# Two attention layers on eight cores: Q, K and V projection groups placed inside the attention tile loop, on two rotating PSUM banks

## The chip, the cores and the metric

The kernel runs on all eight NeuronCores of one Trainium2 chip. Each core computes one of the eight batch elements by itself; nothing is exchanged between cores. The metric is the device time, in microseconds, of the slowest core.

## The reference, cut to what matters

The input is a residual stream of 2048 tokens by 2048 channels per batch element. Two layers follow each other: first a forgetting attention (FoX, 16 heads of 128), then a differential attention (8 heads, each with two score maps of 128 and values of 256). Each layer is a projection, a causal attention, a gate, an output projection and a LayerNorm over the residual.

```python
proj = h @ w_in                        # q | k | v | z (FoX also has forget logits)
# FoX, per head: causal scores with a decay c, softmax, times v
s = q @ k.T * scale + c[query] - c[key];  o = softmax(s) @ v
# differential, per head: two maps, one value matrix, an RMS norm per head
a = softmax(s1) - lam * softmax(s2);  o = rms_norm(a @ v) * gain
x = layer_norm(ALPHA * x + (o * silu(z)) @ w_out)
```

## The kernel before, in words

The input x of a layer lies transposed and in bf16 in SBUF (`Xbuf`, 16 blocks of 128 channels by 2048 tokens). `make_layer` builds a layer. It runs eight units; a unit is two heads of FoX or one head (two maps, m = 0 and 1) of the differential layer, that is 256 columns each of Q, K, V and Z. `do_unit` (line 439) has two parts, one behind the other.

First come the four projections. `proj_fm` (line 441) makes Q and K feature by token: per map four groups of 16 matmuls of 512 columns (line 449), evacuated by ScalarE for Q (line 454) and by VectorE for K (line 456). `proj_tm` (line 460) makes V and Z token by feature: eight groups of 32 matmuls of 256 columns (line 469), evacuated by VectorE for V (line 490) and by ScalarE with Silu for Z (line 497). The groups rotate through PSUM banks 0 to 3. The weights lie in three buffers in rotation, each filled by one DMA of 1 MB on GpSimd's queue (`load_w`, line 299); a load waits until the projection that used its buffer is done. After the last unit's Z projection the four parts of w_out are loaded over x (line 505), for the output projection.

Then comes the attention. Query blocks of 128 tokens are taken in pairs I = 0 to 7. For each pair and each map m the loop runs over key blocks j = 0 to 2I+1; each step is a tile, 144 in a unit. A tile has three stages: `qk` (lines 545 and 548) makes the scores of 256 queries by 128 keys in a PSUM bank, with the causal mask or the bias added by small matmuls; `ex` (lines 565 and 570) is ScalarE's exp from PSUM into one of four SBUF buffers; `pv` (line 579) accumulates the two query blocks' products with V in two further banks. The tile at j = 2I+1 has one query block only and is half as wide. The loop (line 665) issues in step t the scores of tile t, the exp of tile t-1 and the accumulation of tile t-2; scores rotate through banks 0 to 2, accumulators have banks 3 to 6, and bank 7 takes transposes.

When a map of a pair is done, `finalize` (line 604) divides by the softmax sums and applies the gate (FoX), or combines the two maps. In the differential layer the rest is put off by a count of steps (`defer`, `tick`): `stage_b` after 3 steps (sum of squares on VectorE, line 644; Ln and Exp on ScalarE, lines 648 and 650), `stage_c` after 6 (scaling on VectorE, line 655; product with the gate on GpSimd, line 659), `emit_transposes` after 10 (line 591). In FoX the transposes come after 6. What is left at the end of a unit is emitted there, before the next unit's projections.

After eight units the epilogue (line 685) does the output projection with w_out in 16 blocks of 64 matmuls (line 705), adds the residual (line 710) and normalises.

Every engine runs its own queue in the order in which the program emits. A program class (`Prog`) keeps track of which regions an operation reads and writes and puts a semaphore wait ahead of an operation where needed; an operation that waits holds up everything behind it on its engine.

Of the kernel before, what the change touches and what calls it, by code (L numbers as in the profile page):

```python
# [14 lines left out]
S = 2048  # L15
# [161 lines left out]
def build_program(layers):  # L177
# [23 lines left out]
    with ExitStack() as st:  # L201
# [84 lines left out]
        def make_layer(li, Xbuf, Xname, Gbuf, Gname, resid_src, resid_reg, out_dst, out_reg, make_next):  # L286
# [52 lines left out]
            ph["slots0"] = [load_w(0), load_w(2048), load_w(4096)]  # L339
# [99 lines left out]
            def do_unit(u, slots):  # L439
                sq, sk, sv = slots  # L440
                def proj_fm(slot, dstT, r_dst, eng):
                    for m in range(2):
                        for tc in range(4):
                            bk = bank_rr["n"] % 4
                            bank_rr["n"] += 1
                            def g(e, m=m, tc=tc, bk=bk):
                                ins = None
                                for kc in range(KC):
                                    ins = e.matmul(pb[bk][:, :], lhsT=W[slot][:, kc, m * 128:(m + 1) * 128],  # L449
                                                   rhs=Xbuf[:, kc, tc * 512:(tc + 1) * 512], start=(kc == 0), stop=(kc == KC - 1))  # L450
                                return ins
                            P.op("pe", g, reads=rW(slot) + rX(Xname, 0, KC, tc * 512, (tc + 1) * 512), writes=rPB(bk))
                            if eng == "act":
                                fn = lambda e, m=m, tc=tc, bk=bk: e.activation(out=dstT[:, m, tc * 512:(tc + 1) * 512], in_=pb[bk][:, :], func=AF.Copy)  # L454
                            else:
                                fn = lambda e, m=m, tc=tc, bk=bk: e.tensor_copy(out=dstT[:, m, tc * 512:(tc + 1) * 512], in_=pb[bk][:, :])  # L456
                            P.op(eng, fn, reads=rPB(bk), writes=r_dst(m, tc * 512, (tc + 1) * 512))
                            tick()

                def proj_tm(slot, evac):  # L460
                    for bp in range(8):
                        bk = bank_rr["n"] % 4
                        bank_rr["n"] += 1
                        def g(e, bp=bp, bk=bk):
                            ins = None
                            for bb in range(2):
                                b = 2 * bp + bb
                                for kc in range(KC):
                                    ins = e.matmul(pb[bk][:, bb * 256:(bb + 1) * 256], lhsT=Xbuf[:, kc, b * 128:(b + 1) * 128],  # L469
                                                   rhs=W[slot][:, kc, :], start=(kc == 0), stop=(kc == KC - 1))  # L470
                            return ins
                        P.op("pe", g, reads=rW(slot) + rX(Xname, 0, KC, bp * 256, (bp + 1) * 256), writes=rPB(bk))
                        evac(bp, bk)
                        tick()

                proj_fm(sq, qT, r_qT, "act")
                sz_slot = load_w(6144 + 256 * u)
                proj_fm(sk, kT, r_kT, "dve")
                nxt = []
                if u + 1 < 8:  # L480
                    nxt.append(load_w(256 * (u + 1)))

# [9 lines left out]
                if u + 1 < 8:  # L492
                    nxt.append(load_w(2048 + 256 * (u + 1)))
# [368 lines left out]
```

How the kernel before makes its waits and increments, by code:

```python
                def body(e):  # L131
                    seen = {}
                    for o in self.q[ename]:
                        for w in o.waits:
                            if w.dkey is not None:
                                k, s, v = "d:" + w.dkey, dsem[w.dkey], w.dval
                            else:
                                k, s, v = w.eng, sem[w.eng], w.cnt
                            if seen.get(k, 0) < v:
                                e.wait_ge(s, v)
                                seen[k] = v
                        if o.fn is None:
                            continue
                        ins = o.fn(e)
                        if o.dkey is not None:
                            ins.then_inc(dsem[o.dkey], 16)
                        elif o.sig:
                            ins.then_inc(sem[ename], 1)
```

## Time and profile before

| what | value |
|---|---|
| median of 2 timed runs | 3802.84 us (3802.73 to 3802.94) |
| profiled execution | 3790.95 us |
| its span (slowest core, core 3) | 3789.4 us |
| spans of the eight cores | 3763.0 to 3789.4 us |
| mean granted TensorE clock of the eight cores | 0.943 to 0.961 |
| TensorE matmuls busy | 3310.6 us, 87% |
| TensorE weight loads busy | 2110.4 us, 56% |
| ScalarE busy | 1206.1 us, 32% |
| VectorE busy | 937.0 us, 25% |
| GpSimd busy | 174.1 us, 5% |

The span is the time from the first to the last instruction of the slowest core; the execution's own time is 1.5 us above it. Busy times are unions over an engine's instructions; matmuls are pipelined, so that one of 256 columns shows a duration of 0.27 us although the next one begins 0.11 us later. The granted clock is given as a share of TensorE's full 2.4 GHz; 0.50 is 1.2 GHz. "Issue" as a reason for idle time means that the profile shows nothing that the engine waited for.

### The profile page before, as it was taken

The page shows a single profiled execution, that of the slowest core. Times are in us where ns is not written, and L with a number is a line of the kernel's source. Part 1 is how long each engine was busy: PE and PEld are TensorE (multiplying, and loading weights), DVE is VectorE, ACT ScalarE, POOL GpSimd, SP SyncE. Part 2 cuts the span into 40 slices and gives each one's busy share as a digit, 9 for nine tenths or more (in the row PEclk, how much of TensorE's full clock was granted, in tenths as well). Part 3 has the DMA queues.
Part 4 walks back from the last instruction along what each step waited for, and adds up shares of the span by engine and source line. Part 5 has one row for each costly group of instructions (what it writes and reads, how often), then busy time and mean ns, then how long its engine had stood idle before and what let it go on. Part 6 is the DMA issues. An engine that isn't in the chain of part 4 may idle for free.

```text
span 3789.4 us, 65118 instructions; the slowest of 8 cores (3763.0 to 3789.4 us)
## 1 busy us (share of the span) xinstructions
PE 3310.6 (87%) x23540; PEld 2110.4 (56%) x23540; DVE 937.0 (25%) x2562; ACT 1206.1 (32%) x2908; POOL 174.1 (5%) x225
## 2 busy tenths in 40 slices
PE   3889698999897989989897988889797979898898
PEld 3565556565555566534465564747475655647443
DVE  1121112121211121245513121222214131312355
ACT  1061334261606060622305132241415050423311
POOL 1000000000000000000001000000001010100000
PEclk5899799999998999989999999999998999999999
DMA  8934934232266531833320110203020201104243
GB/s 100 50 25 19 28 13 34 22 25 24 23 25 22 22 25 12 141 134 123 134 34 13 23 24 12 35 9 37 1 35 12 34 12 23 24 12 77 92 158 142
DMA packets 155494, 171.08 MB, mean 45 GB/s; under 512 B 5520, under 2 KB 140336, under 8 KB 146480
## 3 DMA queue, kind: packets, MB, share of 16 engines
q0 software_dynamic: 140976, 92.41, 29.8%
q1 hardware_dynamic: 14208, 74.51, 5.2%
q8 instruction: 198, 3.24, 0.3%
q14 instruction: 112, 0.92, 0.1%
HBM read 224.19 MB, written 35.12 MB: 68 GB/s over the span
## 4 chain that ended last, share of the span: by engine, by line
PE 78%; issue 8%; ACT 6%; DVE 4%; DMA 3%; DVEq 0%; ACTq 0%; POOL 0%; POOLq 0%; SPq 0%
PE pb L449 24%; PE pb L469 24%; PE pb L705 12%; PE pb L579 11%; PE pb L545 4%; ACT U L565 4%; PE pb L548 2%; DMA U<-x 2%; PE pb L591 1%; DMA W<-w_in 1%; DVE L L644 1%; DVE ov L638 1%; ACT U L570 1%; DVE rin L635 1%; DVE rin L633 1%
## 5 line engine op out<-in xcount | busy, mean ns | idle before, releaser
L579 PE MATMUL pb<-U 128*128 128x129 bf16 (+1 forms) x4352 | 763.1, 258 | 257.9 <-ACT U L570 149.7
L579 PEld LDWEIGHTS pb<-U 128*128 128x128 bf16 x4352 | 343.0, 100 | 538.1 <-issue 473.4
L545 PE MATMUL pb<-U 128*128 128x256 bf16 (+1 forms) x2304 | 627.7, 280 | 0.0
L469 PE MATMUL pb<-W,XA 128*128 128x256 bf16 x4096 | 460.5, 276 | 40.7 <-issue 40.7
L565 ACT ACTIVATE U<-pb,L 128x256 bf16<-128x256 f32 (+1 forms) x1152 | 452.0, 460 | 56.0 <-PE pb L545 25.5
L449 PE MATMUL pb<-XB,W 128*128 128x512 bf16 x2048 | 459.5, 388 | 0.0
L469 PEld LDWEIGHTS pb<-W,XA 128*128 128x128 bf16 x4096 | 405.9, 99 | 95.7 <-issue 42.5
L449 PE MATMUL pb<-XA,W 128*128 128x512 bf16 x2048 | 450.0, 383 | 6.0 <-DMA W<-w_in 6.0
L469 PE MATMUL pb<-W,XB 128*128 128x256 bf16 x4096 | 448.5, 273 | 0.0
L570 ACT ACTIVATE U<-pb 128x256 bf16<-128x256 f32 (+1 forms) x1152 | 394.3, 371 | 126.4 <-PE pb L548 59.6
L469 PEld LDWEIGHTS pb<-W,XB 128*128 128x128 bf16 x4096 | 400.8, 98 | 48.1
L449 PEld LDWEIGHTS pb<-XB,W 128*128 128x128 bf16 x2048 | 204.3, 100 | 252.1 <-issue 21.4
L449 PEld LDWEIGHTS pb<-XA,W 128*128 128x128 bf16 x2048 | 201.4, 99 | 251.6 <-issue 15.6
L497 ACT ACT_TABLE_LOAD x16 | 20.5, 1283 | 958.4 <-PE pb L469 958.4
L456 DVE CAST U<-pb 128x512 bf16<-128x512 f32 x128 | 88.6, 692 | 824.7 <-PE pb L449 824.7
L545 PEld LDWEIGHTS pb<-U 128*128 128x128 bf16 x2304 | 233.9, 102 | 20.9 <-issue 2.3
L705 PE MATMUL pb<-XA,XB 128*128 128x512 bf16 x1024 | 238.2, 396 | 0.2 <-issue 0.2
L705 PE MATMUL pb<-XB,XA 128*128 128x512 bf16 x1024 | 223.3, 382 | 0.0
L454 ACT ACTIVATE U<-pb 128x512 bf16<-128x512 f32 x128 | 76.4, 597 | 440.6 <-PE pb L449 440.6
L490 DVE CAST U<-pb 128x512 bf16<-128x512 f32 x128 | 88.7, 693 | 381.5 <-PE pb L469 381.5
L497 ACT ACTIVATE U<-pb 128x512 bf16<-128x512 f32 x128 | 76.4, 597 | 334.4 <-PE pb L469 334.3
L705 PEld LDWEIGHTS pb<-XA,XB 128*128 128x128 bf16 x1024 | 102.8, 101 | 133.4 <-issue 24.8
(89 smaller groups left out, 1814.2 us busy)
## 6 DMA issues: line engine op xcount, KB each, us to landing
W<-w_in POOLq DMA_DIRECT2D x64, 1024.0 KB, 16.4
U<-x SPq DMA_DIRECT2D x16, 1024.0 KB, 5.4
x1d<-U SPq DMA_DIRECT2D x16, 1024.0 KB, 3.9
U<-x1d SPq DMA_DIRECT2D x16, 1024.0 KB, 4.9
y<-U SPq DMA_DIRECT2D x16, 1024.0 KB, 3.9
U<-x POOLq DMA_DIRECT2D x16, 512.0 KB, 5.7
XA<-w_out POOLq DMA_DIRECT2D x4, 2048.0 KB, 34.2
XB<-w_out POOLq DMA_DIRECT2D x4, 2048.0 KB, 35.0
```

The source lines that it names most:

```text
L449: ins = e.matmul(pb[bk][:, :], lhsT=W[slot][:, kc, m * 128:(m + 1) * 128], rhs=Xbuf[:, kc, tc * 512:(tc + 1) * 512], start=(kc == 0), stop ...
L454: fn = lambda e, m=m, tc=tc, bk=bk: e.activation(out=dstT[:, m, tc * 512:(tc + 1) * 512], in_=pb[bk][:, :], func=AF.Copy)
L456: fn = lambda e, m=m, tc=tc, bk=bk: e.tensor_copy(out=dstT[:, m, tc * 512:(tc + 1) * 512], in_=pb[bk][:, :])
L469: ins = e.matmul(pb[bk][:, bb * 256:(bb + 1) * 256], lhsT=Xbuf[:, kc, b * 128:(b + 1) * 128], rhs=W[slot][:, kc, :], start=(kc == 0), stop ...
L490: P.op("dve", lambda e: e.tensor_copy(out=dst, in_=src), reads=rPB(bk), writes=r_V(2 * bp, 2 * bp + 2))
L497: P.op("act", lambda e: e.activation(out=sz[:, 2 * bp:2 * bp + 2, :], in_=src, func=AF.Silu), reads=rPB(bk), writes=r_sz(2 * bp, 2 * bp + 2))
L545: ins = e.matmul(pb[bank][:, 0:w], lhsT=kT[:, m, j * 128:(j + 1) * 128], rhs=qT[:, m, q0:q0 + w], start=True, stop=(len(extra) == 0))
L548: ins = e.matmul(pb[bank][:, k * 128:(k + 1) * 128], lhsT=ident[:], rhs=rhs, start=False, stop=(n == len(extra) - 1))
L565: P.op("act", lambda e: e.activation(out=Pt[s][:, 0:w], in_=src, func=AF.Exp, bias=bsel[:, m, j, 2 * I:2 * I + 1], scale=SCALE), reads=rPB ...
L570: P.op("act", lambda e: e.activation(out=Pt[s][:, 0:w], in_=src, func=AF.Exp, scale=SCALE), reads=rPB(bank), writes=rU(PT_OFF + s * 256, P ...
L579: P.op("pe", lambda e, k=k, out=out, rhs=rhs, i=i: e.matmul(out, lhsT=Pt[s][:, k * 128:(k + 1) * 128], rhs=rhs, start=(j == 0), stop=(j == ...
L705: ins = e.matmul(pb[p4][:, :], lhsT=Gbuf[:, kc, b * 128:(b + 1) * 128], rhs=Wo[:, kc, p4 * 512:(p4 + 1) * 512], start=(kc == 0), stop=(kc ...
```

## The change

The tile loop becomes two tiles deep. It issues the scores of tile t+1, the exp of tile t and the accumulation of tile t; scores use banks 0 and 1 in turn, accumulators move to banks 2 to 5, and banks 6 and 7 are given in rotation to projection groups and transposes (`rot_bank`).

The projections are cut into groups that are placed around and in that loop. The Z groups of a unit (8 groups of 32 matmuls) run ahead of its loop. Q and K are made in groups of 16 matmuls of 256 columns, for the 256 tokens of one query pair and one map (`group_fm`); the four groups of pair 0 run ahead of the loop, the four of pair I+1 are placed after each quarter of the tiles of pair I. The V groups of the next unit are placed in the second map of the last pair, one after every second tile; the first unit's V groups run at its start. All Q and K evacuations are on VectorE.

The weight loads follow the new order: V of the next unit after the Z groups, Z and Q of the next unit after the last Q and K group, K of the next unit after the last V group. In the last unit w_out is loaded where Z and Q would be, that is after the last Q and K group. In the differential layer the product with the gate moves from GpSimd to VectorE, the deferred stages are at 10, 14 and 20 steps in place of 3, 6 and 10, what is still deferred is emitted before the next pair's combination, and the rest of a unit is emitted in the steps of the next unit's Z groups (each counts six steps).

```diff
-            ph["slots0"] = [load_w(0), load_w(2048), load_w(4096)]
+            wsl = {}
+            def ensure_load(kind, u):
+                col0 = {"q": 0, "k": 2048, "v": 4096, "z": 6144}[kind] + 256 * u
+                wsl[(kind, u)] = load_w(col0)
+            ensure_load("v", 0)
+            ensure_load("z", 0)
+            ensure_load("q", 0)
...
-                bk = 3 + 2 * m + k
+                bk = 2 + 2 * m + k
...
+            rot = {"n": 0}
+            def rot_bank():
+                bk = 6 + rot["n"] % 2
+                rot["n"] += 1
+                return bk
+
+            def group_fm(slot, m, I, dstT, r_dst):
+                bk = rot_bank()
+                t0 = 256 * I
+                def g(e):
+                    ins = None
+                    for kc in range(KC):
+                        ins = e.matmul(pb[bk][:, 0:256], lhsT=W[slot][:, kc, m * 128:(m + 1) * 128],
+                                       rhs=Xbuf[:, kc, t0:t0 + 256], start=(kc == 0), stop=(kc == KC - 1))
+                    return ins
+                P.op("pe", g, reads=rW(slot) + rX(Xname, 0, KC, t0, t0 + 256), writes=rPB(bk))
+                P.op("dve", lambda e: e.tensor_copy(out=dstT[:, m, t0:t0 + 256], in_=pb[bk][:, 0:256]),
+                     reads=rPB(bk), writes=r_dst(m, t0, t0 + 256))
...
+            def load_wout():
+                for q4 in range(4):
+                    P.dma("pool", "wo%d" % q4,
+                          lambda e, q4=q4: e.dma_start(out=Xbuf[:, 4 * q4:4 * q4 + 4, :], in_=wov[:, 4 * q4:4 * q4 + 4, :]),
+                          writes=rX(Xname, 4 * q4, 4 * q4 + 4, 0, S))
...
+            def do_unit(u):
+                if u == 0:
+                    for bp in range(8):
+                        group_tm(wsl[("v", 0)], bp, evac_v)
+                        for _ in range(6):
                             tick()
...
+                    ensure_load("k", 0)
+                for bp in range(8):
+                    group_tm(wsl[("z", u)], bp, evac_z)
+                    for _ in range(6):
...
+                    ensure_load("v", u + 1)
...
+                def qk_group(I, g4):
+                    m = g4 // 2
+                    if g4 % 2 == 0:
+                        group_fm(wsl[("q", u)], m, I, qT, r_qT)
+                    else:
+                        group_fm(wsl[("k", u)], m, I, kT, r_kT)
+                    if I == 7 and g4 == 3:
+                        if u + 1 < 8:
+                            ensure_load("z", u + 1)
+                            ensure_load("q", u + 1)
+                        else:
+                            load_wout()
+
+                for g4 in range(4):
+                    qk_group(0, g4)
...
-                    return I, m, j, s, i0, nblk, t % 3, 0
+                    return I, m, j, s, i0, nblk, t % 2, 0
...
-                    tb_ = 7
+                    tb_ = rot_bank()
...
+                            while deferred:
+                                deferred.pop(0)[1]()
...
-                                    P.op("pool", lambda e, k=k, blk=blk: e.tensor_tensor(out=gt[:, k, :], in0=ov[:, k, :], in1=sz[:, blk, :], op=ALU.mult),
+                                    P.op("dve", lambda e, k=k, blk=blk: e.tensor_tensor(out=gt[:, k, :], in0=ov[:, k, :], in1=sz[:, blk, :], op=ALU.mult),
...
-                            defer(3, stage_b)
-                            defer(6, stage_c)
-                            defer(10, lambda: emit_transposes(I, gt, gname, 2 * u, 2))
-
-                for t in range(T + 2):
-                    if t < T:
-                        qk(t)
-                    if 0 <= t - 1 < T:
-                        ex(t - 1)
-                    if t - 2 >= 0:
-                        pv(t - 2)
+                            defer(10, stage_b)
+                            defer(14, stage_c)
+                            defer(20, lambda: emit_transposes(I, gt, gname, 2 * u, 2))
+
+                qk(0)
+                for t in range(T):
+                    if t + 1 < T:
+                        qk(t + 1)
+                    ex(t)
+                    pv(t)
                     tick()
-                tick(flush=True)
-                return nxt
+                    I, m, j = tiles[t]
+                    n = m * (2 * I + 2) + j
+                    if I < 7:
+                        if (n + 1) % (I + 1) == 0:
+                            qk_group(I + 1, (n + 1) // (I + 1) - 1)
+                    elif m == 1 and j % 2 == 1 and u + 1 < 8:
+                        group_tm(wsl[("v", u + 1)], (j - 1) // 2, evac_v)
+                        if j == 15:
+                            ensure_load("k", u + 1)
...
+                    do_unit(u)
+                tick(flush=True)
```

`group_tm`, `evac_v` and `evac_z` do what `proj_tm` and its evacuations did, on the rotating banks.

## Rows read from the trace of the kernel before

**Rows 1.** The page: its head, with busy time, share and instructions of each engine.

```profile
PE 3310.6 (87%) x23540; PEld 2110.4 (56%) x23540; DVE 937.0 (25%) x2562; ACT 1206.1 (32%) x2908; POOL 174.1 (5%) x225
```

**Rows 2.** Windows: stretch, us, busy PE PEld DVE ACT POOL (instructions), PEclk, DMA share, GB/s.

```profile
861.00:973.00 112.00, 111.36 (x773) 75.31 (x771) 12.24 (x19) 11.15 (x18) 3.75 (x4) 1.00 0.35 29
973.00:1035.00 62.00, 52.14 (x472) 29.56 (x472) 18.96 (x79) 56.92 (x145) 0.82 (x1) 1.00 0.19 19
2006.50:2102.00 95.50, 69.13 (x564) 49.35 (x563) 38.25 (x135) 53.22 (x162) 11.60 (x17) 0.89 0.10 12
```

**Rows 3.** Instructions by form: count, busy us, mean ns; then ScalarE in time order.

```profile
L565 ACT ACTIVATE U<-pb,L 128x256 bf16<-128x256 f32 x1024 | 419.7, 472 | 50.1 <-PE pb L545 25.5 <-PE pb L579 10.6 <-issue 7.2
L570 ACT ACTIVATE U<-pb 128x256 bf16<-128x256 f32 x1024 | 362.9, 383 | 112.3 <-PE pb L548 47.2 <-PE pb L545 42.8 <-PE pb L579 3.7
...
286.12 3.47 ACT L565 ACTIVATE U<-pb,L 128x256 bf16<-128x256 f32 x9 [0.17 <-PE pb L545]
```

**Rows 4.** Timeline: start us, us, instruction; a FoX unit's first tiles, then differential ones.

```profile
973.98 2.68 ACT L565 ACTIVATE U<-pb,L 128x256 bf16<-128x256 f32 x7
974.60 0.27 PE L579 MATMUL pb<-U 128*128 128x129 bf16 x2 [2.24 <-ACT U L565]
974.71 0.22 PE L545 MATMUL pb<-U 128*128 128x128 bf16 x1
...
2058.19 0.27 PE L545 MATMUL pb<-U 128*128 128x256 bf16 x1
2058.52 0.27 PE L545 MATMUL pb<-U 128*128 128x256 bf16 x1
2058.62 1.04 ACT L570 ACTIVATE U<-pb 128x256 bf16<-128x256 f32 x3 [0.28 <-PE pb L545]
```

**Rows 5.** Timeline: a stall in the differential attention, and a unit's end.

```profile
2052.43 0.38 PE L579 MATMUL pb<-U 128*128 128x257 bf16 x2 [2.44 <-ACT U L570]
...
2098.70 0.20 ACT L648 ACTIVATE rin<-rin 128x2 f32<-128x2 f32 x1 [3.31 <-DVE L L644]
2101.67 0.59 PE L591 MATMUL pb<-ident,gtok 128*128 128x128 bf16 x4 [5.86 <-POOL gtok L659]
```

**Rows 6.** Chain that ended last, longest pieces in time order: start us, us, what.

```profile
110.17 57.36 PE pb L449 x256
373.11 12.09 issue
...
860.75 55.27 PE pb L449 x256
916.02 55.91 PE pb L469 x512
1035.44 56.95 PE pb L449 x256
...
1620.24 15.21 PE pb L705 x64
1893.64 56.43 PE pb L449 x256
...
3553.96 223.19 PE pb L705 x1024
```

**Rows 7.** DMA: weight loads at 861:973 and 291:431, KB each, with median us to landing.

```profile
W<-w_in POOLq DMA_DIRECT2D x4, 1024.0 KB, 16.1
...
W<-w_in POOLq DMA_DIRECT2D x4, 1024.0 KB, 41.1
```

**Rows 8.** Timeline: a score at the low clock.

```profile
2053.68 0.42 PE L545 MATMUL pb<-U 128*128 128x256 bf16 x1
```

**Rows 9.** GpSimd's issues of w_out, and their landing times.

```profile
3459.04 2.97 POOL L505 DMA_DIRECT2D XB<-w_out  x4 [82.32 <-PE pb L548]
...
DMA to landing us min/median/max: 16.1/34.7/52.3
```

**Rows 10.** Timeline: the first block of the FoX layer's output projection.

```profile
1597.98 15.66 PE L705 MATMUL pb<-XA,XB 128*128 128x512 bf16 x64 [0.20 <-issue]
```

More of the change, by code:

```diff
@@ L435, in acc_ap @@
                 w = 129 if fox else 257
-                bk = 3 + 2 * m + k
+                bk = 2 + 2 * m + k
                 return pb[bk][:, 0:w], rPB(bk)
[L439 to L457, printed above, removed]
-                            tick()
[L460 to L473, printed above, removed]
@@ new lines, in group_tm, with g @@
+            def group_tm(slot, bp, evac):
+                bk = rot_bank()
+                def g(e):
+                    ins = None
+                    for bb in range(2):
+                        b = 2 * bp + bb
+                        for kc in range(KC):
+                            ins = e.matmul(pb[bk][:, bb * 256:(bb + 1) * 256], lhsT=Xbuf[:, kc, b * 128:(b + 1) * 128],
+                                           rhs=W[slot][:, kc, :], start=(kc == 0), stop=(kc == KC - 1))
+                    return ins
+                P.op("pe", g, reads=rW(slot) + rX(Xname, 0, KC, bp * 256, (bp + 1) * 256), writes=rPB(bk))
+                evac(bp, bk)
@@ new lines, in evac_v, with evac_z @@
+            def evac_v(bp, bk):
+                if fox:
+                    src = pb[bk][:, :].rearrange("p (b m c) -> p b m c", b=2, m=2)
+                    dst = V4[:, 2 * bp:2 * bp + 2, :, 0:128]
+                else:
+                    src = pb[bk][:, :].rearrange("p (b c) -> p b c", b=2)
+                    dst = V3[:, 2 * bp:2 * bp + 2, 0:256]
+                P.op("dve", lambda e: e.tensor_copy(out=dst, in_=src), reads=rPB(bk), writes=r_V(2 * bp, 2 * bp + 2))
+            def evac_z(bp, bk):
+                src = pb[bk][:, :].rearrange("p (b c) -> p b c", b=2)
+                P.op("act", lambda e: e.activation(out=sz[:, 2 * bp:2 * bp + 2, :], in_=src, func=AF.Silu),
+                     reads=rPB(bk), writes=r_sz(2 * bp, 2 * bp + 2))
@@ L491, in do_unit @@
-                proj_tm(sv, evac_v)
-                if u + 1 < 8:
-                    nxt.append(load_w(2048 + 256 * (u + 1)))
-                def evac_z(bp, bk):
-                    src = pb[bk][:, :].rearrange("p (b c) -> p b c", b=2)
-                    P.op("act", lambda e: e.activation(out=sz[:, 2 * bp:2 * bp + 2, :], in_=src, func=AF.Silu),
-                         reads=rPB(bk), writes=r_sz(2 * bp, 2 * bp + 2))
-                proj_tm(sz_slot, evac_z)
-                if u + 1 < 8:
-                    nxt.append(load_w(4096 + 256 * (u + 1)))
-                else:
-                    for q4 in range(4):
-                        P.dma("pool", "wo%d" % q4,
-                              lambda e, q4=q4: e.dma_start(out=Xbuf[:, 4 * q4:4 * q4 + 4, :], in_=wov[:, 4 * q4:4 * q4 + 4, :]),
-                              writes=rX(Xname, 4 * q4, 4 * q4 + 4, 0, S))
+                    ensure_load("v", u + 1)
@@ L680, in units @@
                     P.op("pool", lambda e: e.memset(V3[:, :, 256:257], 1.0), writes=r_V(0, 16))
-                slots = ph["slots0"]
                 for u in range(8):
-                    slots = do_unit(u, slots)
+                    do_unit(u)
+                tick(flush=True)
             def epilogue(per_block=None):
```

14 lines of the change are left out of this document (1 added, 13 removed).

## The prediction

> **What bounds the kernel now.** I read the page's head first [rows 1]: TensorE is busy 87% of the span, ScalarE 32%. That says a fill of TensorE's idle time could be worth something, not where it lies. The windows by stage [rows 2] split it. In each unit (two FoX heads, or one head of the differential layer) the projections fill TensorE: 111.36 us busy of 112. The attention behind them does not: 52.14 of 62 us in the FoX layer, with ScalarE busy 56.92, and 69.13 of 95.5 us in the differential layer, where ScalarE has 53.22. So there are two regimes, and the reader is to see that the second has two different limits.
>
> *FoX attention.* 144 tiles in some 59 us are 0.40 us a tile. ScalarE's exps, when they run back to back, are (3.47 - 0.47) / 8 = 0.375 us apart [rows 3]. ScalarE paces this stage, and TensorE's own work per tile is short: a pair of accumulations lets the next score start after 0.11 us [rows 4], and a score of 256 columns takes as long (0.33 us from score to score in the differential layer, where the pair has twice the columns), so 0.22 in all.
>
> *Differential attention.* ScalarE's exp is shorter (0.383 us [rows 3]), yet the stage is longer. TensorE stands still 2.44 us in one place per query pair [rows 5], for an exp that was queued behind the Ln of the norm; at the unit's end it waits 5.86 us for GpSimd's product. The granted clock falls to 0.89 of 2.4 GHz over such a stage [rows 2].
>
> The chain of waits [rows 6] gives the unit's length. A FoX unit without disturbance runs from 860.75 to 1035.44 = 174.7 us. Eight take 1597.98 - 110.17 = 1487.8 us [rows 6, 10], 90 us more than eight times 174.7; pieces such as 12.09 us of "issue" in the midst of projections make that up. A differential unit takes (3553.96 - 1893.64) / 8 = 207.5 us.
>
> **The change, part by part.** All is summed against the profiled execution, 3790.95 us; the median of the timed runs, 3802.84, is 11.9 us (0.3%) above it.
>
> *Projection work.* A unit's 256 Q/K matmuls of 512 columns took 55.27 us, its 512 V/Z matmuls of 256 columns 55.91 [rows 6]. Halving Q/K to 256 columns gives 2 x 55.91 = 111.8 instead of 111.2: +0.6 us a unit. The evacuations that move from ScalarE to VectorE in the loop, and the product that moves from GpSimd to VectorE, are hidden: VectorE is busy 19 of 62 and 38 of 95.5 us [rows 2]. Without that cover the product would cost the 11.6 us a stage that GpSimd has now [rows 2].
>
> *The tile loop.* This decides. The old loop issues score t, then accumulation t-2: three score banks. The new one issues score t+1, then accumulation t: two banks, and one tile less ahead. One turn of the dependency is: score start to exp start 0.43 us (2058.19 to 2058.62), the exp 0.47, exp end to accumulation 0.15 (973.98 + 0.47 to 974.60), accumulation to the next score 0.11 (974.60 to 974.71); in the differential layer 0.43 + 0.38 + 0.15 + 0.22 [rows 3, 4]. That is 1.16 us, or 1.18. Over three tiles it is 0.39 each, hidden behind the 0.40 that the stage shows. Over two tiles it is 0.58, or 0.59, and hidden by nothing. A projection group after an accumulation lets the one exp already released finish; the next score is queued behind the group, so the stall is back one tile later. Between two groups with n tiles I get, walking the queue, in FoX 0.22 us for n = 1, 1.16 n/2 for even n, and for odd n 1.16 (n-1)/2 + 0.38. Query pair I has four groups with n = I+1: for I = 0 to 6 that is 4 x (0.22 + 1.16 + 1.54 + 2.32 + 2.70 + 3.48 + 3.86) = 61.1 us. The last pair has 16 tiles without a group and 8 V groups two tiles apart: 16 x 1.16 = 18.6. Less 0.8 for the 16 narrow tiles (score 0.05 us shorter [rows 4], one accumulation of 0.05 less, in every second turn): 78.9 us. To it come 111.8 of projections and 2.0 for the first exp of a unit with its table load, exposed as now (2.24 us [rows 4]). A FoX unit: 192.7 against 174.7, so +18.0 x 8 = **+144 us**. Bounds: +60 if half of the added stalls are filled after all, +180 if no narrow tile gains and each group also costs a bank wait of 0.1 us.
>
> Here a rule can be weighed. A pair of FoX accumulations, each with its own weights to load, passes in 0.11 us [rows 4]. The Trainium skill (TensorE: Matmul & The Clock Gate, LDWEIGHTS) puts a load of 128 columns at 128/1.2 = 107 ns; by that, as an estimate, a FoX pair would take 0.21 us and the loop with its 64 turns 7 us a unit more, +200 in place of +144. The trace disagrees (0.055 us each), and the sum goes by the trace.
>
> *Differential units.* The same walk with 1.18 and 0.33: 4 x 15.48 + 16 x 1.18 = 80.8 us. Three deferred stages move from 3, 6, 10 tiles to 10, 14, 20, so the Ln no longer meets an unfinished sum: of the 2.44 us stalls Ln and Exp stay, 0.20 us each [rows 5], 8 x 0.4 = 3 us a unit. One flush, where query pair 1 ends before pair 0's stages are due, stalls TensorE from the Ln to the transposes, 3 us (2098.70 to 2101.67 [rows 5]). The unit's tail (5.86) runs under the next unit's Z groups. With 2.0 for the first exp and 1.6 for the bias (an estimate: 124 matmuls of 128 columns at half of 0.11, a quarter of it on the path): 111.8 + 80.8 + 9.6 = 202.2 against 207.5, x 8 = **-43 us** (bounds -80, 0).
>
> *Output weights.* The four loads of w_out overwrite x, so they can only go once the last projection group is done. In the old order that is before the whole attention of unit 7; the last one lands 52.3 us after its issue [rows 9], inside 63 or 95 us. In the new order it is before its last query pair alone: 18.6 + 2.3 us in FoX, 18.9 + 6.4 in the differential layer. The fourth issue comes 2.2 us behind the first, so that the first issue lies up to 54.5 us before the last landing, and 34 and 29 us are exposed; in FoX 7 of them stand there already, between the first and second block, for the residual (1613.64 to 1620.24 [rows 6, 10]). **+56 us** (30 to 65).
>
> *Weight loads on GpSimd's queue.* V, Z and Q are issued at least 46 us ahead. K of the next unit goes out with the last V group, 28 us of Z groups and one Q group before its use, where the shortest lead was two projections, 56 us. FoX loads land after 16.1 us in one unit and 41.1 in another [rows 7]; late by 11 us in up to three units is 0 to +34, taken **+17**. Differential ones are taken as in time. GpSimd's queue holds nothing else that waits.
>
> *Clock.* FoX attention at 0.40 us a tile kept 1.00 [rows 2]. At 0.58 TensorE is sparser, above all over the 9 us of the last pair without a group; at 1.2 GHz a score takes 0.42 where it takes 0.27 at 2.4 [rows 4, 8]. Between nothing and 10 us a unit (that stretch and two groups behind it at the low level) I take 2.5: **+20** (0 to +80).
>
> *Stalls in "issue".* The 90 us in FoX units come while a weight load is in flight. There are as many loads, so 0; bounds -90 (they vanish), +30 (four loads in dense stretches in place of three).
>
> Sum: 144 - 43 + 56 + 17 + 20 = +194, so 3985 by the profile, **3997 us** by the timed runs, 5% slower.
>
> **Rivals.** *The groups do fill the idle time (faster).* If two tiles in flight were enough, at the old pace of 0.40 and 0.41 us and each of 36 groups hiding one wait, a FoX unit would be 111.8 + 57.6 - 6.5 + 2 = 164.9 (-9.8) and a differential one 111.8 + 59.0 - 2.9 + 9.6 = 177.5 (-30); with 67 for w_out, whose cover shrinks by a third, that is -251 in all: 3552. It decides if a turn costs under 0.80 us. For it speaks TensorE's idle 10 and 26 us per unit [rows 2]; against it that the terms of the turn sum to 1.16 [rows 3, 4]. The Trainium skill (Perfetto Trace Analysis, Optimization Strategy) says that interleaving regimes with different contended engines may help; that would be this case. The trace has the two regimes, but no row of a loop two tiles deep.
>
> *The stalls in "issue" vanish.* With other load times, and no low clock or late K: 144 - 43 + 56 - 90 = +67, so 3870: within 2%. For it: units at 174.7 show that a FoX unit can be free of them. Against: the cause is not visible in the trace.
>
> *The low clock sticks.* If it holds through the V groups of the last pair in FoX, 28 us of them take twice as long: 8 x 28 = 224 more than forecast, 4221. Against: projections rise to 1.00 again [rows 2].
>
> **How the numbers follow.** The forecast has 0.69, the filled loop 0.14, the vanished stalls 0.12, the sticking clock 0.05. The unknowns of the forecast taken together (loop -84 to +36, differential -37 to +43, clock -20 to +60, issue -90 to +30) make it some -125 to +95 if they don't all fall one way; the range 3870 to 4090 holds that and the edge of the second rival, leaving out the filled loop and the sticking clock. About 2% is what a measurement can tell from no change: faster 0.14, same 0.12, slower 0.74.
>
> **What would show it.** Right: in FoX stretches without groups accumulations come 0.58 us apart in pairs, each waiting for ScalarE; ScalarE is idle between exps until the score; a FoX unit of some 190 us, a differential one of 202; TensorE waiting some 30 us for w_out before each output projection. Wrong: accumulations still 0.40 us apart beside groups, or Z groups waiting for their weights.

## The result and the profile after

Over all its runs the changed kernel takes 4195.95 us in the median, against 3802.84 before. On this chip the cores of one die sometimes run a whole execution at a lower clock; comparisons leave such runs out, and where too few others were left for an interval, the text gives a time or a unit's length instead. The ratio by these comparisons is **1.0985, with a 95% interval of 1.0947 to 1.1023**. The profiled execution took 4174.04 us, its span (core 3) 4172.3, that is 382.9 above the 3789.4 of before. The sign was forecast; the time lies above the range of 3870 to 4090.

I cut both spans at the same places: the first projection matmul of a layer, its last transpose (TensorE's last matmul before the output projection), and the first projection of the second layer.

| stretch | before, us | after, us | difference | forecast |
|---|---|---|---|---|
| to the first projection | 110.2 | 118.2 | +8.0 | 0 |
| eight FoX units | 1487.4 | 1767.3 | +279.9 | +181 (loop 144, late K 17, clock 20; "issue" 0) |
| FoX: wait for w_out and epilogue | 295.9 | 336.5 | +40.6 | +27 |
| eight differential units | 1660.2 | 1672.1 | +11.9 | -43 |
| differential: wait and epilogue | 235.8 | 278.3 | +42.5 | +29 |
| span | 3789.4 | 4172.3 | +382.9 | +194 |

The head of the page after, to be laid beside [rows 1]: TensorE's own busy time hardly grew, its share fell.

```profile
PE 3342.2 (80%) x27636; PEld 2495.0 (60%) x27636; DVE 1106.4 (27%) x3074; ACT 1204.2 (29%) x2794; POOL 90.5 (2%) x97
```

The chain that ended last, after, answering to [rows 6] (start us, us, what). L457 x64 is the first four Q and K groups of a unit, so their starts give the units' lengths.

```profile
118.16 57.58 PE pb L471 x512
...
379.38 6.99 PE pb L457 x64
...
404.83 14.17 issue
...
538.35 8.28 issue
...
563.88 10.59 issue
...
591.13 12.58 issue
...
622.93 14.01 issue
...
857.17 6.99 PE pb L457 x64
...
1059.32 6.99 PE pb L457 x64
...
1263.09 6.99 PE pb L457 x64
...
2278.95 6.99 PE pb L457 x64
...
2488.10 6.99 PE pb L457 x64
...
3736.31 6.99 PE pb L457 x64
...
3936.93 223.10 PE pb L731 x1024
```

A FoX unit without long stalls takes 202.2 to 203.8 us (857.17, 1059.32, 1263.09), a differential one (3736.31 - 2278.95) / 7 = 208.2. The second FoX unit, from 379.38 to its end at 652.59, takes 273.2: five pieces of "issue" of 8 to 14 us stand in it. The sixth (1263.09 to 1539.74) looks the same; the others hold next to none. On the other seven cores the second and the sixth are the long ones as well, with 266 to 278 and 230 to 271 us.

*The turn is as forecast.* The timeline after, FoX, last query pair without a group, accumulations only (start us, us, what; in brackets the idle time and who ended it):

```profile
1186.04 0.27 PE L597 MATMUL pb<-U 128*128 128x129 bf16 x2 [0.22 <-ACT U L583]
...
1186.59 0.27 PE L597 MATMUL pb<-U 128*128 128x129 bf16 x2 [0.17 <-ACT U L583]
...
1187.19 0.27 PE L597 MATMUL pb<-U 128*128 128x129 bf16 x2 [0.22 <-ACT U L583]
```

They come 0.55 and 0.60 us apart, 1.15 per two tiles, where the walk said 1.16, and each waits for ScalarE. In the second map of that pair, V groups come every 4.65 us: 3.50 for a group's matmuls and 1.15 for the two tiles between.

What TensorE waited for, after (line, releaser: us in total, times, longest):

```profile
PE pb L597 <- ACT U L583: 233.7, 545, 2.0
...
PE pb L471 <- issue: 96.0, 11, 18.0
...
PE pb L731 <- DMA XA<-w_out: 47.8, 1, 47.8
PE pb L731 <- DMA XB<-w_out: 42.6, 1, 42.6
...
PE pb L471 <- ACT U L488: 18.6, 14, 2.1
...
PE pb L457 <- DMA W<-w_in: 3.0, 1, 3.0
```

The first of these lines is the price of the shallower loop. The last, 3.0 us, is all that late K weights cost. Before, the same waits stood at

```profile
PE pb L579 <- ACT U L565: 54.3, 121, 7.3
...
PE pb L469 <- issue: 40.7, 8, 12.1
```

### The profile page after: what moved, and what is told of

It is laid out like the page before. It is cut to its first block, busy times and chain, and to the rows that moved or that the text cites. A ratio compares the mean times of both kernels' runs of the same rounds, so it can differ in the third digit from the quotient of the medians.

```text
span 4172.3 us, 73317 instructions; the slowest of 8 cores (4087.6 to 4172.3 us)
## 1 busy us (share of the span) xinstructions
PE 3342.2 (80%) x27636; PEld 2495.0 (60%) x27636; DVE 1106.4 (27%) x3074; ACT 1204.2 (29%) x2794; POOL 90.5 (2%) x97
## 4 chain that ended last, share of the span: by engine, by line
PE 71%; ACT 10%; issue 10%; DVE 2%; DMA 2%; another core or an unknown queue 2%; ACTq 1%; DVEq 0%; POOL 0%; POOLq 0%
PE pb L457 23%; PE pb L471 22%; PE pb L731 11%; PE pb L597 9%; ACT U L583 6%; PE pb L563 4%; ACT U L588 3%; PE pb L566 1%; DMA U<-x 1%; DMA W<-w_in 1%; ACTq L140 1%; PE pb L609 1%; DVE L L664 1%; DVE ov L675 0%
## 5 line engine op out<-in xcount | busy, mean ns | idle before, releaser
L583 ACT ACTIVATE U<-pb,L 128x256 bf16<-128x256 f32 (+1 forms) x1152 | 493.1, 460 | 841.6 <-PE pb L563 594.5
L461 DVE CAST U<-pb 128x256 bf16<-128x256 f32 x512 | 217.1, 424 | 1302.4 <-PE pb L457 778.8
L457 PE MATMUL pb<-XA,W 128*128 128x256 bf16 x4096 | 502.4, 278 | 21.9 <-issue 18.9
L457 PE MATMUL pb<-XB,W 128*128 128x256 bf16 x4096 | 502.9, 279 | 0.0
L457 PEld LDWEIGHTS pb<-XA,W 128*128 128x128 bf16 x4096 | 393.9, 99 | 76.5 <-issue 23.0
L457 PEld LDWEIGHTS pb<-XB,W 128*128 128x128 bf16 x4096 | 403.5, 100 | 57.4 <-issue 1.5
L484 DVE CAST U<-pb 128x512 bf16<-128x512 f32 x128 | 88.7, 693 | 540.1 <-PE pb L563 344.4
L731 PEld LDWEIGHTS pb<-XB,XA 128*128 128x128 bf16 x1024 | 100.6, 98 | 164.9 <-issue 45.4
L488 ACT ACTIVATE U<-pb 128x512 bf16<-128x512 f32 x128 | 76.4, 597 | 345.2 <-PE pb L471 345.0
L736 DVE SCALAR_TENSOR_TENSOR U<-U,pb 128x512 f32<-128x512 f32 x128 | 85.9, 685 | 240.4 <-PE pb L731 240.4
```

Source lines behind the costliest of these rows:

```text
L457: ins = e.matmul(pb[bk][:, 0:256], lhsT=W[slot][:, kc, m * 128:(m + 1) * 128], rhs=Xbuf[:, kc, t0:t0 + 256], start=(kc == 0), stop=(kc == ...
L461: P.op("dve", lambda e: e.tensor_copy(out=dstT[:, m, t0:t0 + 256], in_=pb[bk][:, 0:256]), reads=rPB(bk), writes=r_dst(m, t0, t0 + 256))
L484: P.op("dve", lambda e: e.tensor_copy(out=dst, in_=src), reads=rPB(bk), writes=r_V(2 * bp, 2 * bp + 2))
L488: P.op("act", lambda e: e.activation(out=sz[:, 2 * bp:2 * bp + 2, :], in_=src, func=AF.Silu), reads=rPB(bk), writes=r_sz(2 * bp, 2 * bp + 2))
L583: P.op("act", lambda e: e.activation(out=Pt[s][:, 0:w], in_=src, func=AF.Exp, bias=bsel[:, m, j, 2 * I:2 * I + 1], scale=SCALE), reads=rPB ...
L731: ins = e.matmul(pb[p4][:, :], lhsT=Gbuf[:, kc, b * 128:(b + 1) * 128], rhs=Wo[:, kc, p4 * 512:(p4 + 1) * 512], start=(kc == 0), stop=(kc ...
```

## The experiments

Theory at the outset: the missing score bank is the cause of the slower units, and the surplus over the forecast comes from four other things: "issue" stalls with loads in flight, a bank rotation that I had not walked, sums that wait on VectorE, and a w_out that lands later than before. The rivals are in each expectation.

**Three score banks with the groups in the loop.** The changed kernel, scores two tiles ahead on banks 0 to 2, accumulators on 3 to 6, one bank for the groups in the loop. Ahead of the loop the groups rotate over four banks in place of two, so this run moves that as well.

```diff
-                    return I, m, j, s, i0, nblk, t % 2, 0
+                    return I, m, j, s, i0, nblk, t % 3, 0
...
-                    if t + 1 < T:
-                        qk(t + 1)
+                    if t + 2 < T:
+                        qk(t + 2)
```

> The changed kernel with one thing undone: three score banks and the scores two tiles ahead again; one bank is left for groups and transposes inside the loop (ahead of it the groups rotate over four). If the depth of the loop is the cause: accumulations in the last pair's stretch without groups come 0.40 us apart again in FoX (0.58 in the changed kernel), a clean FoX unit goes from 203 to some 178 us, a differential one from 208 to some 185, about 380 us less in all, ratio to the kernel before 0.99 to 1.01. If the groups in the loop are the cause (bank waits, VectorE's queue, halved Q/K matmuls): units of 200 and 205 us, ratio about 1.09.

Windows over one clean unit of each layer, core 3 (stretch, us, busy PE PEld DVE ACT POOL with instructions, PEclk, DMA share, GB/s):

```profile
1019.61:1202.04 182.43, 161.58 (x1507) 131.70 (x1505) 39.36 (x122) 65.37 (x154) 4.57 (x4) 1.00 0.30 24
2351.95:2550.11 198.16, 178.03 (x1599) 146.57 (x1597) 63.40 (x192) 62.21 (x172) 4.56 (x4) 0.97 0.18 22
```

182.4 and 198.2 us, against 203 and 208. One run took 3963.31 us, about 1.04 of before, between the two expectations: depth is the larger part of what a FoX unit loses, and not all of the loss. The lost bank is worth some 20 us of a FoX unit without long stalls and 10 of a differential one; up to 2 of the 20 may come from the four banks ahead of the loop (a wait of 2.06 us, below). Over the eight FoX units core 3 took 1640.6 us in place of 1767.3, since the long stalls stay. The differential unit missed its forecast of 185: more than depth is wrong there. Even with the bank back, groups in the loop leave a FoX unit 7.7 us longer than the 174.7 of before.

**Two banks without the groups.** The kernel before with two score banks and scores one tile ahead, nothing else.

```diff
-                    return I, m, j, s, i0, nblk, t % 3, 0
+                    return I, m, j, s, i0, nblk, t % 2, 0
...
-                for t in range(T + 2):
-                    if t < T:
-                        qk(t)
-                    if 0 <= t - 1 < T:
-                        ex(t - 1)
-                    if t - 2 >= 0:
-                        pv(t - 2)
-                    tick()
+                qk(0)
+                for t in range(T):
+                    if t + 1 < T:
+                        qk(t + 1)
+                    ex(t)
+                    pv(t)
+                    tick()
```

> The kernel before with one part of the change alone: two score banks, scores one tile ahead, projections left where they were. If the depth is the cause: 0.58 us a tile in FoX, a clean unit of 174.7 + 22 = 197 us, a differential one of some 225; ratio 1.08 to 1.09. If the groups are the cause: ratio under 1.02.

Ratio 1.145 (1.1428 to 1.1473). The chain and a window over the attention of one FoX unit (columns as above):

```profile
814.45 56.95 PE pb L449 x256
...
1034.44 57.88 PE pb L449 x256
```

```profile
926.00:1034.44 108.44, 78.20 (x493) 45.01 (x492) 19.16 (x79) 64.32 (x146) 1.14 (x1) 0.52 0.14 11
```

A FoX unit takes 220.0 us, against 197 forecast, and a differential one 235.4 against 225. The FoX loop took 108.44 / 144 = 0.75 us a tile, not 0.58, and the granted clock stood at 0.52 nearly throughout, 1.2 GHz in place of 2.4; before, the same stage had 1.00 [rows 2]. The difference, 108.4 - 144 x 0.58 = 24.9 us, is close to the 23 by which the unit missed its forecast. So with two banks the groups do help: they take the unit from 220 to 203, and there the clock stays up.

**w_out early.** The changed kernel, but in unit 7 all Q and K groups run ahead of the loop, so that w_out is loaded before the whole attention.

```diff
-                for g4 in range(4):
-                    qk_group(0, g4)
+                for I in range(8 if u == 7 else 1):
+                    for g4 in range(4):
+                        qk_group(I, g4)
```

> The changed kernel with unit 7's Q and K groups all ahead of its loop, so that w_out is loaded under the whole loop. If the two waits for w_out (47.8 and 42.6 us) are exposed time: they go, unit 7 loses its fill and gets some 4 us longer per layer, net -80 us, ratio 1.075 to 1.08. If the time comes back as another wait ahead of the output projection (the residual): ratio 1.09 to 1.10.

Ratio 1.0832 (1.0772 to 1.0892), about 58 us less than the changed kernel. TensorE no longer waits for w_out. The loads' landing, min/median/max; first the changed kernel, then this one:

```profile
DMA to landing us min/median/max: 17.2/44.7/65.3
```

```profile
DMA to landing us min/median/max: 16.5/34.7/51.7
```

The last landing of 65.3 goes back to 51.7, near the 52.3 of [rows 9]. In the changed kernel the first residual rows and the two LayerNorm vectors are loaded while w_out is still under way, and each is slow: the residual takes 28.5 us, against a median of 5.3 in that kernel.

```profile
U<-x SPq DMA_DIRECT2D x2, 1024.0 KB, 28.5
```

The old order kept these loads apart from w_out, and so does this run, which has the old landing times. It gains less than the 90.4 us of waiting, since the last units get longer: FoX's from 141.3 to 161.7 us, the differential one by some 4. FoX's last loop, now without groups, ran at a granted clock of 0.52 for its 105.8 us, as in the last experiment.

**No FoX weight loads, after and before.** Both kernels without the FoX loads after the first four; units 1 to 7 use what lies in the buffers.

```diff
                 wstate["n"] += 1
+                if fox and wstate["n"] > 4:
+                    return slot
```

> The changed kernel without the FoX layer's weight loads after the first four: units 1 to 7 of that layer compute with what lies in the three buffers (left out: loading those weights). No instruction of TensorE, ScalarE or VectorE goes. Theory (the long stalls in issue, 53 us in the eight FoX units beyond eight clean ones, come with a 1 MB load in flight): all FoX units take some 203 us like the clean ones, the eight units 1768 -> about 1630, so 140 us less, ratio 1.098 -> about 1.06. Rival (the stalls go with the number of instructions that TensorE has to fetch, 17% more of them than before, and not with the loads): nothing moves, about 1.098, and pieces of 8 to 18 us of issue stay in the chain of the FoX units.

> The kernel before with the same loads left out (FoX weights after the first four). Theory: its 90 us of long stalls in the FoX units go too, 3803 -> about 3713, ratio about 0.977, and the difference between the two kernels without loads shrinks by the 53 us that the stalls grew. Rival (stalls from the number of instructions): ratio 1.00.

Ratios 1.0611 (1.0548 to 1.0674) and 0.9815 (0.9786 to 0.9843). The eight FoX units took 1606.7 us instead of 1767.3, and 1404.0 instead of 1487.4. In the changed kernel without loads, all that is left of "issue" in the FoX units is one piece (waits of TensorE, columns as above):

```profile
PE pb L473 <- issue: 2.9, 1, 2.9
```

The instructions of the engines are the same, the long stalls are gone (the longest left on any core is 6.5 us): they need loads in flight. Without them the difference between the two kernels' FoX layers is 202.7 us, with them 279.9.

**Which loads.** In the differential layer the same 1 MB loads cause no stall. In the changed kernel its loads land after 11.7 to 18.1 us, FoX's after 23 to 92, the slowest of them those for units 2 and 6. So three kernels: every FoX load takes unit 0's columns, or unit 2's, or reads from the differential layer's matrix at its own columns (rows of 8192 numbers instead of 8208).

```diff
+                if fox:
+                    col0 = col0 // 2048 * 2048          # second kernel: + 512; third: col0
+                wsrc = winv                             # third kernel, in FoX: w_in[1]
...
-                      lambda e: e.dma_start(out=W[slot][:], in_=winv[:, :, col0:col0 + 256]), writes=rW(slot))
+                      lambda e: e.dma_start(out=W[slot][:], in_=wsrc[:, :, col0:col0 + 256]), writes=rW(slot))
```

> The changed kernel; every weight load of the FoX layer takes the columns of unit 0 (left out: the right weights of units 1 to 7). Same loads, same instructions, same places. In the changed kernel the second and the sixth unit take 272 us and the others 202 to 210; in those two the loads for units 2 and 6 take 47 to 91 us to land, elsewhere 23 to 48. Theory (the slow loads belong to the columns read): no unit near 272, all eight 200 to 210, FoX layer's units 1758 -> about 1630. Rival (they belong to the place in the sequence of loads, or of instructions): second and sixth unit stay at about 272.

> As the last, with the columns of unit 2 for every load of the FoX layer. Theory (columns): every unit becomes as slow as the second and sixth were, 260 to 275 us each, FoX layer's units 1758 -> about 2100. Rival (place): second and sixth at 272, the others at 203, as in the changed kernel.

> The changed kernel; the FoX layer's weights are read from the differential layer's matrix, whose rows are 8192 long instead of 8208, at the same column numbers (left out: the FoX weights). Theory (the length of a row makes the loads slow, and with them the fetch of instructions): loads land in 13 to 18 us as they do in the differential layer, no piece of issue above 4 us in the FoX units, units 200 to 203, FoX layer's units 1758 -> about 1600, like the run without loads. Rival (the FoX layer's own activity makes them slow, not the rows): landing times of 23 to 91 us and units of 272 stay.

The loads between 378 and 1500 us (queue, count, KB each, median us to landing): unit 0's columns, unit 2's, the other matrix.

```profile
W<-w_in POOLq DMA_DIRECT2D x21, 1024.0 KB, 28.7
```

```profile
W<-w_in POOLq DMA_DIRECT2D x18, 1024.0 KB, 50.7
```

```profile
W<-w_in POOLq DMA_DIRECT2D x22, 1024.0 KB, 14.0
```

The eight FoX units took 1641.7, 2148.5 and 1596.4 us, all three near the forecast; the whole programs 4059.61, 4548.72 and 3987.25 (one run each). With unit 2's columns every unit but the last, which loads no further weights, took 250 to 312 us, more widely spread than the 260 to 275 forecast. So it isn't the place in the sequence that makes a unit slow; **it is what the loads read**: the columns, and the matrix they come from. The two matrices differ in the length of a row (16 numbers) and in where they lie in memory, and no run separates these two.

What TensorE waits for in such a stall can be read from the DMA records of the same traces. They hold packets of 16 KB of the kind "instruction" on queue 8, 198 before and 230 after; their number grows by 16%, that of TensorE's matmuls by 17%. Over all eight cores, from 120 us on, the kernel before has 77 pieces of "issue" above 1 us and the changed one 90. Every one of them ends 1.1 to 1.6 us after such a packet has landed; of moments taken at random, about 6 in 100 lie so close behind one. So TensorE waits, by all signs, for its own instructions, though no run moved these packets alone. The pieces sum to 390 us before and to 901 after: not many more of them, but twice as long.

With the other matrix there is no piece of "issue" left in these units, and windows over two of them (columns as above) give a FoX unit free of it:

```profile
559.09:755.84 196.75, 164.38 (x1507) 131.01 (x1505) 38.81 (x122) 68.71 (x154) 4.57 (x4) 1.00 0.19 23
755.84:957.97 202.13, 169.93 (x1506) 133.73 (x1505) 38.89 (x122) 68.81 (x154) 4.56 (x4) 0.97 0.19 22
```

They differ by the clock alone (TensorE's idle time is 32.4 and 32.2 us): 196.75 us at 1.00, 202.13 at 0.97. The Trainium skill (DMA: Bandwidth & Descriptors, How a descriptor splits into AXI transactions) says that a transfer which does not start on a 256-byte boundary is split from the boundary below it, with the bytes before its start fetched for nothing. For our pieces of 1 KB that would be five transactions instead of four in three rows of four, as an estimate 14.0 x 1.19 = 16.6 us. The sign agrees, the size does not: the loads took 28.7 and 50.7, and the rule has nothing on columns.

**Two repairs of the changed kernel.** A transpose no longer moves the bank rotation on, and the sums of squares stand straight behind the combination.

```diff
                     tb_ = rot_bank()
+                    rot["n"] -= 1
...
-                            def stage_b():
-                                for k in range(2):
-                                    P.op("dve", lambda e, k=k: e.scalar_tensor_tensor(out=sqj[:, :], in0=ov[:, k, :], ...
+                            for k in range(2):
+                                P.op("dve", lambda e, k=k: e.scalar_tensor_tensor(out=sqj[:, :], in0=ov[:, k, :], ...
+                            def stage_b():
```

> The changed kernel with two repairs: a transpose no longer moves the rotation of the two group banks on, and the sums of squares stand straight behind the combination on VectorE instead of ten steps later. Theory (rotation costs 2.2 us a FoX unit where a Z group finds the bank of the Z group just done; the sums queued behind an evacuation hold the Ln, some 3.7 us a differential unit): clean FoX unit 203 -> about 201, differential 208 -> about 204, whole time 30 to 60 us less, about 4120. Rival (the two-tile turn hides these: what waits here would wait there): units stay at 203 and 208.

One run took 4154.61 us. The chain, starts of three differential units:

```profile
3315.74 6.99 PE pb L457 x64
...
3520.70 6.99 PE pb L457 x64
...
3725.14 6.99 PE pb L457 x64
```

The whole time missed the forecast of some 4120: it lies among the changed kernel's own 4149 to 4196. These two units are 205.0 and 204.4 us long, the others up to 206.7, against 208.2; the layer's units together take 1650.9 us in place of 1672.1. TensorE's wait for the Silu (18.6 us after) is not among its waits any more, but others stand in its place, 42.9 us in all, the largest of them

```profile
PE pb L457 <- DVE rin L654: 20.2, 32, 0.7
```

By the edit a group that follows a transpose takes the transpose's bank, and VectorE has to empty it first. The FoX units together did not gain (1773.8 us), and the stalls of the slow loads vary by more than the repair could give; the two of them without a long stall took 199.1 and 202.2. So the gain of the differential units is shown, for the two repairs together, and most of it has to come from the sums: the Silu cost such a unit 0.6 us (4.3 in seven). For the rotation only a wait is shown to go, and new ones to come.

**The late norm alone.** The kernel before, three score banks, no groups in the loop; only the deferred stages move: sums straight behind the combination, Ln and Exp after 8 steps, scaling after 12, transposes after 18, and what is left is emitted before the next combination.

```diff
+                            while deferred:
+                                deferred.pop(0)[1]()
...
-                            defer(3, stage_b)
-                            defer(6, stage_c)
-                            defer(10, lambda: emit_transposes(I, gt, gname, 2 * u, 2))
+                            defer(8, stage_b)
+                            defer(12, stage_c)
+                            defer(18, lambda: emit_transposes(I, gt, gname, 2 * u, 2))
```

> The kernel before with later deferred stages alone (the sums of squares straight behind the combination, Ln and Exp after 8 tiles, scaling after 12, transposes after 18, and what is left emitted before the next pair's combination). If the 2.4 us stalls of the differential layer come from the Ln that waits for VectorE: some 2 us less in seven pairs and less time at the low clock, a differential unit of 185 to 192 us in place of 207.5, ratio 0.96 to 0.97. If the stall only moves (to the transposes, or to the flush): ratio 0.99 to 1.00.

One run took **3676.99 us**, about 0.968 of before. The chain, first V matmuls of three differential units:

```profile
1948.74 55.89 PE pb L469 x512
...
2142.05 55.89 PE pb L469 x512
...
2334.61 55.89 PE pb L469 x512
```

193.3 and 192.6 us, against 207.5; FoX units stay at 174.8.

**And the tail under the next unit.** The same kernel, with what is left at a unit's end emitted during the next unit's projections.

```diff
-                tick(flush=True)
                 return nxt
...
                     slots = do_unit(u, slots)
+                tick(flush=True)
```

> The late norm alone (the run at 3677 us) with one more piece of the change: what is still deferred at a unit's end is emitted in the steps of the next unit's projections instead of at the end of the unit. Theory: the wait of some 6 us at a differential unit's end goes (8 x 6 = 47), and about 1 us of each FoX unit: differential unit 193 -> 187, FoX 174.8 -> 174, time about 3628, ratio about 0.955. Rival (the tail was hidden behind the start of the next projections, or its pieces then stall TensorE among the groups): unit stays at 193, ratio about 0.967.

Ratio **0.9542 (0.9468 to 0.9616)**, profiled span 3615.9 us: the fastest version. The chain, FoX V matmuls of two units, then first Q matmuls of differential ones:

```profile
744.59 55.91 PE pb L469 x512
...
918.22 55.91 PE pb L469 x512
...
2075.71 55.27 PE pb L449 x256
...
2260.62 55.27 PE pb L449 x256
...
2446.14 55.35 PE pb L449 x256
```

173.6, and 184.9 and 185.5 us. So this part of the change, in a form with the sums ahead, steps of 8, 12 and 18 and the product still on GpSimd, is worth 22 us of every differential unit; in the changed kernel nothing is left of it, 208.2 against 207.5.

## Why the prediction was wrong

**The loop (forecast +144, with the clock's 20 a FoX unit of 195.2).** Right in its mechanism, some 4 us a unit too small in size. The turn is 1.15 us. The bank is what the loss hangs on: three banks take 20 us off a unit, and two banks alone add more to the old loop than the walk said. Without slow loads a FoX unit takes 196.75 us at full clock, 4.0 above the 192.7 of the walk. Some 2.1 of the 4.0 is a wait that the walk left out. The timeline after, at the end of a unit's Z groups:

```profile
1030.88 0.28 PE L609 MATMUL pb<-ident,gtok 128*128 128x128 bf16 x2
1031.18 1.28 ACT L488 ACT_TABLE_LOAD   x1 [7.55 <-PE pb L609]
...
1032.48 0.60 ACT L488 ACTIVATE U<-pb 128x512 bf16<-128x512 f32 x1
...
1033.22 3.00 PE L471 MATMUL pb<-W,XA 128*128 128x256 bf16 x26 [2.06 <-ACT U L488]
```

The transposes take one of the two rotating banks. The next Z group then lands on the bank of the Z group just done, and waits for its Silu and the table load. I had let the rotation alternate between groups alone. The remaining 1.9 us I can't assign. The clock costs up to 5.4 us a unit (196.75 against 202.13); the mean of the first seven units of that run is 199.6, so 2.8, where 2.5 was forecast. One reading in the walk was wrong without harm: the 0.055 us from one accumulation to the next is their spacing, while a weight load itself takes 0.10 us in the trace before (343.0 us busy, mean 100 ns at line 579) and overlaps the next one. The Trainium skill (Perfetto Trace Analysis, Optimization Strategy) says that the same gap in every repetition can mean that there isn't PSUM enough for the next tile. The 0.17 to 0.22 us ahead of each accumulation were such a gap, and one more bank took 20 us off the unit.

**"Issue" 0 (bounds -90, +30): the step that failed most.** "As many loads, so 0" took the stall to be a property of a load. Leaving the loads out saves 1487.4 - 1404.0 = 83.4 us before and 1767.3 - 1606.7 = 160.6 after, so the term is +77 on the profiled core (+87.5 if the run with the other matrix stands for after), over twice my upper bound. The profiled core has the longest stalls of the eight in both kernels; by the two ratios, 0.9815 before and 1.0611 against 1.0985 after, the term is some +72. [Rows 7] could have warned me: its loads took 16.1 us beside a unit free of stalls and 41.1 beside one that holds a stall of 12.09 [rows 6]. That the stalls need loads in flight, that what is read makes them long, and that each ends just behind a packet of instructions, is shown. Why the same loads cost twice as much in the new order is not. They land later there (between 378 and 1500 us, a median of 43.0 us against 25.2), there are more instructions (27636 matmuls against 23540), and a stall now also stops a loop with one tile less in hand; no run separates these.

**Late K, +17:** 3.0 us on the profiled core. The K loads were late only once.

**Differential units, -43: measured +11.9.** The walk of the loop holds here as well; the norm doesn't. I wrote that the Ln "no longer meets an unfinished sum". The timeline after shows that it does:

```profile
2336.49 0.42 DVE L461 CAST U<-pb 128x256 bf16<-128x256 f32 x1 [0.68 <-PE pb L563]
...
2337.90 0.20 ACT L668 ACTIVATE rin<-rin 128x2 f32<-128x2 f32 x1 [3.08 <-DVE L L664]
...
2338.81 0.38 PE L597 MATMUL pb<-U 128*128 128x257 bf16 x2 [1.99 <-ACT U L588]
```

The sums (L664) were put off by ten steps together with the Ln, and stand on VectorE behind a group's evacuation (L461) which waits for a TensorE group of some 1.7 us. ScalarE's Ln then waits for the sum, the exps behind it wait for the Ln, TensorE waits for the exp. I had called the evacuations hidden because VectorE was idle enough; its idle share says nothing about an in-order queue that waits. With the sums moved ahead the units take 204.4 to 206.7, still 2 to 4 above my 202.2. Another part is the transposes' wait for VectorE's product, which I had at 3 us a unit: after, seven units have 31.6 us of it, 4.5 each.

**w_out, +56 (30 to 65): measured +83** (47.7 + 42.7 of waiting, less 7.1 and 0.2 that the epilogues give back). The place was right. The landing time was taken from a kernel that loads w_out apart from the residual and the LayerNorm vectors: 52.3 us in FoX, 50.5 in the differential layer. Beside them it is 65.3 and 64.8.

**The start, 0: +8.0.** Not studied; on the profiled cores of the runs here it is 100.7 to 122.6 us.

Together: 194 forecast, and +77 for slow loads, +55 for the differential layer, +27 for w_out, +8 for the start, +22 for the FoX loop, clock and late K taken together (1606.7 - 1404.0 = 202.7 against 181) make the 382.9.

**The rivals.** The filled loop is out: accumulations don't come 0.40 us apart, and a turn costs 1.15, above the 0.80 where it would have decided. The vanished stalls went the other way. The sticking clock was not at work in the changed kernel (0.97 to 1.00 in clean units), but it is real: the loop with two banks and no groups ran at 0.52.

## What to carry to other kernels

Before interleaving work into a pipelined loop, count what it takes from the loop: here one PSUM bank less ahead cost some 20 us a unit, and even with that bank back the groups left a FoX unit 7.7 us longer than before. A load is not priced by its size and count but by what it reads and what else is under way. Split a change: one part of it, in a slightly different form, made the old kernel 4.6% faster, while the whole made it 9.9% slower.

## What the runs showed of the hardware

- A 1 MB load of 256 columns took 14.0 us (median) from the matrix with rows of 8192 numbers, and 28.7 or 50.7 from the one with rows of 8208, by the columns read (profiled cores; over all cores 10.6 to 16.9, 18.6 to 28.7 and 45.3 to 50.8). Row length and place in memory were not separated.
- While slow loads are in flight TensorE stands still for up to 18.0 us with no releaser in the profile. Each such piece above 1 us, 77 before and 90 after, ended 1.1 to 1.6 us after a 16 KB packet of the kind "instruction" had landed. With the loads from the other matrix none above 1 us is left in the FoX units.
- The FoX loop with two score banks and no groups in it ran at a granted clock of 0.52 (1.2 GHz) in two kernels, for 108.44 and 105.8 us; with three banks and no groups it ran at 1.00 [rows 2], with two banks and groups between at 0.97 to 1.00 in units without long stalls.
